# Sample attention dealt by steps, the convolutions' roundings moved, and the norm of q run beside the third convolution

## The diff under test

In the second samples' attention of each layer, TensorE's four chunks are handed out in steps after every sample, where before three whole chunks came after samples 3, 5 and 7 and one ahead of them; VectorE's matching work moves to samples 2, 4, 6 and 7. In the convolution stage VectorE takes both of its chunks inside the convolution, ScalarE rounds two chunks ahead of each SiLU, and the squares, sums, roots and reciprocals of q use the scratch `tmpB` and are started before the SiLU of v. The weight steps of the stage stay nine chunks on TensorE.

```diff
@@ sample_attend, TensorE
-                        deal(n, 10, 1)
+                        fill(10)
...
-                            deal(n, (0, 8, 8, 8, 8, 8, 8, 12)[b], int(b in (3, 5, 7)))
+                            fill(((0, 8, 8, 8, 8, 8, 8, 12), (0, 8, 8, 8, 8, 9, 8, 9))[n][b])
+                        if n:
+                            stream(4)
@@ convolutions and norms, TensorE
                     for i, s in enumerate((GQ, GK, GV)):
                         tail(i, s)
-                        stream(2)
+                        stream(1 if s == GV else 2)
                     pe.wait_ge(sem.tails_ok, base.tails_ok + 3)
-                    stream(1)
                     pe.wait_ge(sem.tk_ok, base.tk_ok + 1)
-                    ones_sum(1, tmpA)
-                    pe.wait_ge(sem.normed, base.normed + 1)
+                    ones_sum(1, tmpB)
+                    stream(2)
+                    pe.wait_ge(sem.rs, base.rs + 1)
                     ones_sum(2, tmpA)
                     pe.wait_ge(sem.normed, base.normed + 2)
@@ ScalarE
-                        act.activation(tmpA, src, ACT.Square).then_inc(sem.sq, 1)
+                        act.activation(tmpB if n == 1 else tmpA, src, ACT.Square).then_inc(sem.sq, 1)
...
-                        mm = act.activation(tmpA, bb[:, :, 0:T], ACT.Sqrt, scale=scale, bias=eps)
+                        mm = act.activation(tmpB if n == 1 else tmpA, bb[:, :, 0:T], ACT.Sqrt, scale=scale, bias=eps)
...
-                    for i, s in enumerate((GQ, GK, GV)):
-                        stream(1)
+                    for i, s in enumerate((GQ, GK)):
+                        stream(2)
                         ahead()
                         conv_out(i, s)
-                        stream(1)
-                    stream(1)
+                    act.wait_ge(sem.conv_act, base.conv_act + 2)
+                    squares(1, H(GQ))
+                    stream(1)
+                    roots(1, float(HD), eps[:, 0:1])
+                    ahead()
+                    conv_out(2, GV)
                     act.wait_ge(sem.conv_act, base.conv_act + 3)
-                    squares(1, H(GQ))
-                    roots(1, float(HD), eps[:, 0:1])
-                    act.wait_ge(sem.normed, base.normed + 1)
                     squares(2, H(GK))
+                    stream(2)
                     roots(2, 1.0, eps[:, 1:2])
@@ sample_attend, VectorE
-                        stream(1)
+                        if n:
+                            ahead()
+                        else:
+                            stream(1)
...
-                            if b in ((1, 3, 5), (3, 5, 7))[n]:
+                            if b in ((1, 3, 5), (2, 4, 6, 7))[n]:
                                 stream(1)
+                            if n and b < 7 and b % 2 == 0 and b:
+                                ahead()
@@ conv and normed, VectorE
-                            if k == 2:
+                            if k == 2 or (k == 3 and i < 3):
                                 stream(1)
                                 ahead()
...
-                        v(dve.reciprocal(tmpA, tmpA))
-                        dve.tensor_tensor(H(s), H(s), tmpA, ALU.mult).then_inc(sem.normed, 1)
+                        root = tmpB if n == 1 else tmpA
+                        v(dve.reciprocal(root, root))
+                        dve.tensor_tensor(H(s), H(s), root, ALU.mult).then_inc(sem.normed, 1)
...
                     for i, s in enumerate((GQ, GK, GV)):
                         conv(i, s)
-                        stream(1)
                     stream(1)
                     normed(1, GQ)
                     normed(2, GK)
```

## What the kernel has to compute

```python
h = x @ p['w_in']                                        # all branches and 5 x 2048 gate columns
conv_out, new_conv = causal_conv(conv_in, conv_buf, p['conv_w'], p['conv_b'])   # width 4
gq, gk, gv = split(silu(conv_out[..., :3 * BRANCH_W]), 3)
q_a = l2norm(heads(gq)) * HEAD_DIM ** -0.5               # x * rsqrt(sum(x * x) + eps)
k_a = l2norm(heads(gk))
o_a, new_gdn = gated_delta_chunked(q_a, k_a, heads(gv), g, beta, s_gdn)
...
# sparse attention of a sample: keys and values picked by an indexer, then
logits = q . k_g * HEAD_DIM ** -0.5 ; prob = softmax(logits) ; o_b = prob . v_g
...
merged = sum over 5 branches of sigmoid(gate) * (y @ w_branch)
y = layer_norm(ALPHA * x + merged @ p['w_out'])
```

## The kernel as it stood

| | |
|---|---|
| median of 3 runs | 2928.69 us |
| the profiled execution's own time | 2929.16 us |
| its span in the trace | 2927.4 us |
| TensorE matmuls busy | 2771.9 us (95%) |
| VectorE busy | 1734.6 us (59%) |
| ScalarE busy | 988.5 us (34%) |
| mean granted TensorE clock | 0.979 of full |
| memory traffic | 166 GB/s over the span |

### One profiled run, no edit

The page is one execution under the profiler, slowest core; times in us unless marked ns, Lnnn a source line. Parts: engine busy times, 40 slices in busy tenths (PEclk is TensorE's granted clock), DMA queues, the critical chain, the costliest instruction groups (busy, mean ns, idle before and its releaser), DMA issues. The chain is left out here.

```text
span 2927.4 us, 50203 instructions
## 1 busy us (share of the span) xinstructions
PE 2771.9 (95%) x21654; PEld 2640.4 (90%) x21654; DVE 1734.6 (59%) x2649; ACT 988.5 (34%) x1330; POOL 177.9 (6%) x204
## 2 busy tenths in 40 slices
PE   8999989989999999999999999899899999999997
PEld 7998979979889898899999988899798998989997
DVE  1464577676765747455434746766767657564555
ACT  1433342223342332334224333322333423323342
POOL 0000000010000003100000110000000000031000
PEclk9999999999999999999999999999999999999998
DMA  6776554466656557666547764444666565576763
GB/s 207 191 210 185 158 136 109 126 169 162 169 148 178 145 152 214 194 177 197 159 138 200 205 191 139 125 117 135 156 175 170 152 178 144 158 221 185 209 168 115
DMA packets 832301, 487.87 MB, mean 167 GB/s; under 512 B 26132, under 2 KB 812820, under 8 KB 831602
## 3 DMA queue, kind: packets, MB, share of 16 engines
q1 hardware_dynamic: 810208, 411.98, 52.1%
q0 software_dynamic: 19840, 66.75, 7.3%
q10 hardware_dynamic: 2032, 5.93, 0.6%
HBM read 468.38 MB, written 16.47 MB: 166 GB/s over the span
## 5 line engine op out<-in xcount | busy, mean ns | idle before, releaser
L711 PE MATMUL mb<-xsplit,wsplit 128*128 128x264 f32 (+1 forms) x5312 | 1566.1, 295 | 27.6 <-DVE wsplit L1614 26.7
L712 PE MATMUL mb<-xsplit,wsplit 128*128 128x264 f32 (+1 forms) x5312 | 1518.2, 286 | 0.0
L713 PE MATMUL mb<-xsplit,wsplit 128*128 128x264 f32 (+1 forms) x5312 | 1517.1, 286 | 0.0
L711 PEld LDWEIGHTS mb<-xsplit,wsplit 128*128 128x128 f32 (+1 forms) x5312 | 1010.1, 190 | 61.2 <-issue 42.1
L712 PEld LDWEIGHTS mb<-xsplit,wsplit 128*128 128x128 f32 (+1 forms) x5312 | 1010.7, 190 | 3.7
L713 PEld LDWEIGHTS mb<-xsplit,wsplit 128*128 128x128 f32 (+1 forms) x5312 | 1004.9, 189 | 1.1
L1614 DVE TENSOR_TENSOR wsplit<-ring,wsplit 128x1024 fp32r<-128x1024 f32 (+2 forms) x664 | 777.1, 1210 | 229.2 <-ACT wsplit L1312 216.7
L1312 ACT ACTIVATE wsplit<-ring 128x1024 fp32r<-128x1024 f32 (+2 forms) x664 | 662.3, 1043 | 114.8 <-PE mb L713 73.1
L1354 ACT ACTIVATE gbuf<-mb 128x264 f32<-128x264 f32 x160 | 62.6, 391 | 809.0 <-PE mb L713 783.6
L1665 DVE TENSOR_TENSOR gbuf<-gbuf,mb 128x264 f32<-128x264 f32 x128 | 54.8, 428 | 360.8 <-PE mb L669 271.0
L669 PE MATMUL mb<-work,bring 128*128 128x264 f32 x1024 | 248.5, 385 | 0.0
(11 more groups left out here) (491 smaller groups left out, 2268.9 us busy)
## 6 DMA issues: line engine op xcount, KB each, us to landing
ring<-in_w_in_dram SPq DMA_DIRECT2D x592, 512.0 KB, 4.7
bring<-in_w_branch_dram SPq DMA_DIRECT2D x160, 256.0 KB, 3.4
ring<-in_w_out_dram SPq DMA_DIRECT2D x64, 512.0 KB, 4.4
ring<-in_w_mem_kv_dram SPq DMA_DIRECT2D x32, 512.0 KB, 3.6
work<-in_cache_mem_k_dram POOLq DMA_DIRECT2D x16, 512.0 KB, 6.2
work<-in_cache_mem_v_dram POOLq DMA_DIRECT2D x16, 512.0 KB, 5.5
work<-in_state_gdn_dram POOLq DMA_DIRECT2D x8, 512.0 KB, 5.1
out_s_gdn_dram<-work POOLq DMA_DIRECT2D x8, 512.0 KB, 4.4
```

Source lines behind the costliest of these rows:

```text
L711: pe.matmul(bank[0:n, 0:T], wh, ah, start=first, stop=False)
L712: pe.matmul(bank[0:n, 0:T], wh, al, start=False, stop=False)
L713: mm = pe.matmul(bank[0:n, 0:T], wl, ah, start=False, stop=last)
```

## On the chip

The edit saved 1.0% of the run time.

The kernel takes 2899.95 us after the change, the median of 3 runs (2897.19 to 2900.6), against 2928.69 us: 28.7 us less, a ratio of 0.9897 with a 95% interval of 0.9878 to 0.9916. The forecast was 2913 us.

A forecast was written before the change was run, and what follows sets the result against it. TensorE, busy 95% of the span, was taken to bound the kernel. Two layers of 7 + 3 us gave 20 us, less some 4 us of later waits: 2928.7 - 16 = 2912.7, say 2913 us, range 2899 to 2926.

The forecast's parts named there:

- That TensorE's steps stay the same and only idle time and clock can be won: Whole kernel: TensorE's weight steps are unchanged, so only idle time and clock in the two touched stages can be won.
- About 7 us back per layer: Convolution stage: 10.8 us of TensorE idle time and about 5 us of clock cost should yield about 7 us per layer.
- about 3 us of idle time stay before TensorE's last wait of the stage: Convolution stage: one reciprocal before the last wait stays, leaving about 3 us of idle time.
- That moving the roundings ends TensorE's starvation in front of the SiLUs: Convolution stage: ScalarE, held at a SiLU, rounds no weights and TensorE starves; moving the roundings should end it, no separate size.
- VectorE becomes the limit, about 3 us per layer: Samples' attention: VectorE, already busy 16.91 of 20 us, becomes the limit, so about 3 us per layer are won.
- steps between the samples cover those: Samples' attention: TensorE's 7.4 us of waits for VectorE's products, over both layers, are covered by steps between the samples.
- Less some 4 us of waits that appear later: Whole kernel: some 4 us are taken off the 20 us of gain for waits that appear later.
- The rival, denser VectorE work and one more table load on ScalarE (2936 us): Both stages: denser VectorE work delays split weights, TensorE's clock falls more often, ScalarE loads another table; about 2936 us; slower 0.07.

## Afterwards

### Why the prediction came out too small

The main cause of the measured gain of 28.7 us is that q's norm runs beside the third convolution. With this alone, the roundings where they were and the samples untouched, the kernel took 2908.35 us against 2929.06 us, 20.7 us less, a ratio of 0.9927 (0.9911 to 0.9942), and the convolution stage fell from 95.1 and 95.4 us to 85.2 us in both layers. The move has three parts that no run separates: a second scratch, ScalarE's squares and root of q ahead of v's SiLU, and two of TensorE's weight chunks moved from ahead of q's sums to between q's and k's. The samples' dealing alone took 2920.49 us, 8.6 us less, a ratio of 0.9962 (0.9949 to 0.9976), and is the other third.

The forecast was 16 us of gain, and the profiled span lost 29.2 us. Of the 13.2 us between them 4.9 us lie in the term for the convolution stage, 3.5 us in that for the samples (with 1.5 us just behind them), 4.0 us in the deduction for waits that appear later, and 0.8 us elsewhere.

**That TensorE's steps stay the same and only idle time and clock can be won: held.** Its instructions are unchanged; the span lost 16.6 us of its idle time and 12.6 us of its busy time, the latter by a higher granted clock. TensorE is busy 95% of the span, but in the convolution stage it was not the engine to count on, as the next step shows.

**"About 7 us back per layer" in the convolution stage: the term that was too small.** It gave 8.7 and 10.2 us. The forecast took its 7 us from TensorE's idle time and clock, by a list of TensorE's waits. The loss sat in the chain through VectorE. Before, VectorE stood idle ahead of both reciprocals, 4.87 and 3.39 us, since each waited for a root that waited for sums that waited for squares. The second of them in the kernel before:

```profile
418.45 6.75 DVE L2022 RECIPROCAL work<-work 128x1056 f32<-128x1056 f32 x1 [3.39 <-ACT work L1471]
```

With q's sums taken under the third convolution, q's reciprocal of 6.75 us had its input ready, k's root was ready when VectorE had done q's multiply and one chunk's work, and both waits were gone. VectorE's work in the stage is 73.1 to 73.4 us in every variant. In layer one the stage lasted 95.1 us before, 91.8 us with the roundings moved, 86.4 us with all changed and 85.2 us with the norm moved, and VectorE's idle time in it was 21.7, 18.6, 13.3 and 12.0 us. With the norm alone moved, its 8.3 us of waits for roots went and those for roundings fell from 7.2 to 5.8 us, together 9.7 of the 9.9 us that the stage lost. Busy and idle time add up to the stage for every engine, so these sums alone do not name the chain. Two measurements speak for it: with the norm alone moved TensorE's 3.7 us of starvation stayed and the stage was as short as without them, and in the kernel before 3.4 us more of low clock on TensorE made a layer only 0.3 us longer. The 8.3 us that VectorE waited for roots would have been a nearer guess than 7 us. The forecast also let about 3 us of idle time stay before TensorE's last wait of the stage. It was 1.6 us there, but 4.0 us stayed ahead of q's sums.

**That moving the roundings ends TensorE's starvation in front of the SiLUs: the starvation went, but beside the moved norm that was worth nothing.** Alone, the roundings gave a ratio of 0.9978 (0.9968 to 0.9988): waits for roundings of 6.0 us vanished on VectorE and 2.9 us came back as a longer wait for the roots. On top of the moved norm nothing could be measured (0.9936 with them, 0.9927 without, and the intervals overlap). There the traces show other waits in place of the old ones. TensorE, no longer starved, came to q's sums 4.0 us before the squares were ready and ran the sums at the lower clock; ScalarE then waited 5.71 us for TensorE's chunk before it rounded the next weights; and VectorE stood idle for that rounding for 5.90 us. In layer two TensorE's wait was 4.0 us as well, and VectorE's 4.7 us. Layer one of the kernel after:

```profile
384.77 3.86 PE L1019 MATMUL bb<-work,tab 128*128 128x264 f32 x8 [3.97 <-ACT work L1467]
...
395.52 0.39 ACT L1372 ACTIVATE work<-mb 128x264 f32<-128x264 f32 x1 [5.71 <-PE mb L713]
...
396.96 2.36 DVE L1618 TENSOR_TENSOR wsplit<-ring,wsplit 128x1024 fp32r<-128x1024 f32 x2 [5.90 <-ACT wsplit L1314]
```

The same sums with the norm alone moved:

```profile
384.88 2.02 PE L1017 MATMUL bb<-work,tab 128*128 128x264 f32 x8 [1.55 <-ACT work L1465]
```

That these waits ate up what the roundings gave is read from the traces; no run isolates it.

**"VectorE becomes the limit, about 3 us per layer" in the samples' attention: the limit came as forecast, the term was too small.** The stage lost 3.1 and 4.9 us, and 1.5 us more just behind it in layer one. From the third sample's product to the logits VectorE had no wait and was busy for 24.32 of 24.80 us in layer one, and TensorE waited 1.68 us for it at the logits:

```profile
core 0: us, PE busy (x) PEld busy (x) DVE busy (x) ACT busy (x) POOL busy (x), PEclk, DMA share, GB/s
1134.70:1159.50 24.80, 23.12 (x151) 19.76 (x150) 24.32 (x31) 8.12 (x10) 11.25 (x12) 1.00 0.94 278
```

```profile
1159.35 0.62 PE L874 MATMUL bb<-work,tab 8*32 8x257 f32 x2 [1.68 <-DVE small L1854]
```

What the forecast missed is VectorE's idle time ahead of its products. Before, VectorE waited 9.2 us for TensorE's branch products in the stage of layer one, 4.45 us of them just ahead of its first product for a sample; after, 2.9 us. That first product began 22.9 us into the stage before and 18.4 us after. The forecast also gave the gain to TensorE's steps alone ("steps between the samples cover those"). With TensorE's side dealt in steps and VectorE's order kept, the ratio was only 0.999 (0.998 to 1.0), because VectorE still stood before its first merge for 5.32 us with the first broadcast already done. With VectorE's side alone it was 0.9997 (0.9987 to 1.0007), because VectorE then waited 4.80 us for a first broadcast that TensorE had behind a whole chunk. Most of the gain needs both orders to fit each other.

**"Less some 4 us of waits that appear later": failed.** New waits appeared inside the two stages and are in their times already; outside them no loss was left over. All stretches outside the two stages and the 1.5 us behind the samples changed by 0.8 us, to the faster side. That is a net figure of one profiled execution each: the stretch ahead of the first convolution stage was 2.3 us longer, the one from there to the samples of layer one 4.0 us shorter, and the same one in layer two 2.1 us longer, though their code is unchanged.

**The clock.** At the samples the granted clock was 0.94 over the stage before and 1.00 after; the low spell began amid two idle spells of TensorE of 1.60 and 2.08 us, and neither was left. The Trainium skill, "TensorE: Matmul & The Clock Gate", section "HAM oscillation — how this bites in real kernels", reckons the cost of throttled time as that time multiplied by the share of clock that is missing. By that rule, 3.4 us at half clock cost 1.7 us. The traces agree only as an upper bound. Where the two layers of one kernel differed by 3.4 us of low clock in the convolution stage, the layer with more of it was longer by 0.2 to 0.4 us in three of the kernels with the norm as before, by 1.3 us in a fourth, and by 1.1 to 1.2 us in those with all of the stage changed. In the kernel before, part of the loss was hidden in TensorE's wait for VectorE at the stage's end, 0.7 us in the layer with more low clock and 1.8 us in the other. In the kernel after that wait was 1.6 us in both, and why 1.2 us were lost there and not 1.7 us is open. How the 10 us per layer divide between idle time and clock was not isolated by a run.

**The rival, denser VectorE work and one more table load on ScalarE (2936 us): did not happen.** TensorE's starvation for split weights fell from 26.7 to 18.9 us over the span and its mean granted clock rose from 0.979 to 0.984. Each layer has one more load, of 1.28 us, and ScalarE is busy only 41 of 86 us in the stage. The Trainium skill, "ScalarE: Activation LUTs", section "What ACT_TABLE_LOAD costs", gives 1283 ns for the load, and 2.66 us for a switch with a drain. The load agrees with the trace; for the drain, the load for k's root began 0.01 us after the rounding before it had ended, and the root 0.02 us after the load, so none is seen there.

### What to carry to other kernels

When three engines hand a serial chain round (squares, sums, roots, reciprocals), list the waits of every engine in the chain, and not only those of the busiest one. Starting the chain of the first operand under the last piece of unrelated work, with a buffer of its own, was worth 9.9 us in a layer where TensorE had waited 6.9 us for the squares. Two waits around one chain need not add: taking away the starvation gave some 5 us alone and nothing once the norm had been moved. And when filler work is dealt out more finely on the engine that makes it, the engine that consumes it has to be re-ordered in the same step, or it stands in front of a chunk that now ends later, as VectorE did here for 5.32 us.

### What the runs showed that was not expected

The length of a stage and the low clock in it can be loosely tied: layers one and two of the kernel before had a granted clock of 0.95 and 0.93 in the convolution stage and took 95.1 and 95.4 us. And a new limit showed itself for VectorE once its products started earlier: it waited 2.7 us for the gathered keys of sample 2, in layer one of the kernel after, a wait for memory that the kernel before had hidden.

```profile
DVE gbuf L1669 <- PE mb L669: 2.9, 2, 2.1
DVE work L1850 <- DMA work<-in_cache_dsa_k_dram,rowsU: 2.7, 1, 2.7
```
